# Per-sequence decode outputs of a retention stage: padded-query accumulation into rows, or transposed four-column outputs with one turn at the end

## The edit

The decode outputs are computed transposed. For each sequence the state itself (128x128) is the stationary operand and the 4 decayed query columns of that sequence are the moving one; a second matmul adds the within-chunk part with `v_s` (32x128, a copy of the decode tokens' values made by GpSimd) stationary and 4 columns of `attT_s` moving. The eight pairs write 8 x 4 columns of `ps[4]`, values down the partitions. VectorE copies the 128x32 result to `oT_s`, and TensorE transposes it, after `outputs(1)`, into the place where the block lay before. The zero-padded `qd_s`, its clearing on GpSimd and its multiply on VectorE are gone.

```diff
+        v_s = sb("v_s", [NS, P])
-        qd_s = sb("qd_s", [P, DB * (NS + DQ)])
-        qd_own = qd_s[:].rearrange("p (b x) -> p b x", b=DB)[:, :, 0:DQ]
+        oT_s = sb("oT_s", [P, NS])
...
 (sync)
-                    sp.wait_ge(k_dec, 2 * h + 2)
+                    sp.wait_ge(k_dec, 3 * h + 3)
...
 (gpsimd)
-            g.memset(qd_s[:], 0.0).then_inc(pl, 1)
...
                 g.tensor_tensor(kds[:], kr[0:NS, 8:9, :].broadcast_to([NS, DB, P]), cols[0:NS, 1:1 + DB].unsqueeze(2).broadcast_to([NS, DB, P]), ALU.mult).then_inc(k_dec, 1)
+
+                pool.wait_ge(os_mm, h)
+                g.tensor_copy(v_s[:], raw_v[0:NS, 8, :]).then_inc(k_dec, 1)
                 pool.wait_ge(var_ok, h + 1)
...
 (vector)
                 v.tensor_tensor(qd[:], qT[:], qdec[:], ALU.mult).then_inc(qd_ok, 1)
-                if h == 0:
-                    dve.wait_ge(pl, 5)
-                dve.wait_ge(os_mm, h)
-                v.tensor_tensor(qd_own, qT[:, S:S + NS].rearrange("p (b q) -> p b q", b=DB), qdec[:, S:S + NS].rearrange("p (b q) -> p b q", b=DB), ALU.mult).then_inc(qs_ok, 1)
...
+                dve.wait_ge(os_mm, h + 1)
+                v.tensor_copy(oT_s[:], ps[4][:, 64:64 + NS]).then_inc(os_ev, 1)
                 split(CH * h + 4)
                 for n in range(NT):
...
                     else:
-                        dve.wait_ge(os_mm, h + 1)
+                        dve.wait_ge(os_T, h + 1)
                         v.bn_stats(bst[0:NS, n, :], ps[4][0:NS, P:2 * P]).then_inc(dv, 1)
...
 (tensor)
-                pe.wait_ge(k_dec, h * 2 + 2)
-                pe.wait_ge(rv_in, 16 * h + 16)
+                pe.wait_ge(k_dec, h * 3 + 3)
                 pe.wait_ge(kv_ok, h * 8)
                 keys_values(0)
...
                 pe.wait_ge(qd_ok, h + 1)
-                pe.wait_ge(qs_ok, h + 1)
                 pe.wait_ge(head_in, 80 * h + 80)
-                out_s = ps[4][0:NS, P:2 * P]
-                t_.matmul(out_s, attT_s[:], raw_v[0:NS, 8, :], start=True, stop=False)
                 for b in range(DB):
-                    mm = t_.matmul(out_s, qd_s[:, NS * b:NS * (b + 1)], st_in[:, b, :], start=False, stop=b == DB - 1)
+                    out = ps[4][:, 64 + DQ * b:64 + DQ * (b + 1)]
+                    t_.matmul(out, st_in[:, b, :], qd[:, S + DQ * b:S + DQ * (b + 1)], start=True, stop=False)
+                    mm = t_.matmul(out, v_s[:], attT_s[:, DQ * b:DQ * (b + 1)], start=False, stop=True)
                 mm.then_inc(os_mm, 1)
...
                 outputs(1)
+                pe.wait_ge(os_ev, h + 1)
+                t_.transpose(ps[4][0:NS, P:2 * P], oT_s[:], ident[:]).then_inc(os_T, 1)
                 gates(h, 11, UNITS)
```

More of the change, by code:

```diff
@@ L843, in retention @@
         rq_in, rk_in, rv_in, head_in, pl, dv, q_rot, k_rot, k_dec, turned, ev, qd_ok, att_mm, att_ok, kv_mm, kv_ok, o_mm, \
-            os_mm, qs_ok, var_ok, rstd_ok, nb_ok, norm_ok, state_out, sto_ok, g_ev, sig_ok, srg_ok, \
+            os_mm, os_ev, os_T, var_ok, rstd_ok, nb_ok, norm_ok, state_out, sto_ok, g_ev, sig_ok, srg_ok, \
             r_turned, r_ev, r_out, gng_in, lat_in, lat_dv, lat_var, lat_rstd, ckv_ok, kr_ok, lat_out = [sem(n) for n in (
                 "rq_in rk_in rv_in head_in pl dv q_rot k_rot k_dec turned ev qd_ok att_mm att_ok kv_mm kv_ok o_mm "
-                "os_mm qs_ok var_ok rstd_ok nb_ok norm_ok state_out sto_ok g_ev sig_ok srg_ok "
+                "os_mm os_ev os_T var_ok rstd_ok nb_ok norm_ok state_out sto_ok g_ev sig_ok srg_ok "
                 "r_turned r_ev r_out gng_in lat_in lat_dv lat_var lat_rstd ckv_ok kr_ok lat_out").split()]
@@ L935, in _ @@
             g.memset(krp, 0.0).then_inc(pl, 1)
-            g.memset(qd_s[:], 0.0).then_inc(pl, 1)
             pool.wait_ge(rot_in, 16)
-            pool.wait_ge(pl, 5)
+            pool.wait_ge(pl, 4)
             cos, sin = rot[:, 0], rot[:, 1]
@@ L1029, in latents @@
                 dve.wait_ge(lat_dv, 6)
-                dve.wait_ge(pl, 5)
+                dve.wait_ge(pl, 4)
                 v.tensor_tensor(krp[:, :, NOPE:NOPE + HALF], t16[:, 0], t16[:, 1], ALU.subtract).then_inc(kr_ok, 1)
```

## What the kernel has to compute

```python
def step(S, xs):
    qc, kc, vc = xs
    att = jnp.einsum('bihd,bjhd->bhij', qc, kc) * dmask[None]
    o = (jnp.einsum('bhij,bjhv->bihv', att, vc)
         + jnp.einsum('bihd,bhdv->bihv', qc * q_dec[None, :, :, None], S))
    S = S * s_dec[None, :, None, None] + jnp.einsum('bjhd,bjhv->bhdv', kc * k_dec[None, :, :, None], vc)
    return S, o
...
def head_norm(o, g, dtype):          # on o of every token, over the 128 value columns
    mu = jnp.mean(o, axis=-1, keepdims=True)
    var = jnp.mean(jnp.square(o - mu), axis=-1, keepdims=True)
    n = (o - mu) * lax.rsqrt(var + LN_EPS)
```

## The kernel as it stood

| | |
|---|---|
| median of 3 runs | 2015.1 us (2012.2 to 2016.07) |
| the profiled execution | 2016.07 us, span 2014.3 us |
| TensorE matmul busy | 1862.6 us (92% of the span), 8692 instructions |
| TensorE weight load busy | 1271.0 us (63%) |
| VectorE, ScalarE, GpSimd busy | 701.2, 435.0, 374.9 us |
| from 190 to 500 us, where the retention lies | TensorE matmul busy 294.78 of 310 us, VectorE 121.85, ScalarE 65.40, GpSimd 74.61 |
| TensorE granted clock in the four parts of that stretch | 0.98, 1.00, 0.98, 1.00 |

### One profiled run, no edit

One profiled execution on the slowest core, in us unless ns is written; L12 is line 12 of the kernel. 1 busy time (PEld: TensorE's weight loads), 2 busy tenths in 40 slices (PEclk: granted clock), 3 DMA queues, 4 the chain that ended last, 5 costly groups with the idle time before them and its releaser, 6 DMA issues. The chain is left out here.

```text
span 2014.3 us, 24757 instructions
## 1 busy us (share of the span) xinstructions
PE 1862.6 (92%) x8692; PEld 1271.0 (63%) x8692; DVE 701.2 (35%) x1527; ACT 435.0 (22%) x873; POOL 374.9 (19%) x305
## 2 busy tenths in 40 slices
PE   8999899899888878899889989999999999999990
PEld 8999899899554545598776544444444444444440
DVE  3111442642264343564566622221222222122224
ACT  3111121221443332311221001111111111111114
POOL 0000330330200000000225712222222222222213
PEclk9999999999899998899998999999999999999995
DMA  6221633341312122354115179999999999999965
GB/s 222 85 84 45 176 101 118 126 125 66 116 28 67 33 63 86 132 192 148 52 63 225 33 254 351 383 377 382 369 369 367 361 376 360 374 365 366 347 185 200
DMA packets 142237, 411.64 MB, mean 204 GB/s; under 512 B 18644, under 2 KB 88308, under 8 KB 124548
## 3 DMA queue, kind: packets, MB, share of 16 engines
q1 hardware_dynamic: 117634, 319.77, 42.5%
q0 software_dynamic: 21504, 73.87, 14.0%
q10 hardware_dynamic: 3026, 17.04, 2.1%
HBM read 339.11 MB, written 73.96 MB: 205 GB/s over the span
## 5 line engine op out<-in xcount | busy, mean ns | idle before, releaser
L2266 PE MATMUL e_G<-wb,e_xT 128*128 128x512 f32 x1088 | 480.3, 594 | 0.3 <-ACT e_xT L2134 0.3
L2266 PEld LDWEIGHTS e_G<-wb,e_xT 128*128 128x128 f32 x1088 | 207.3, 191 | 261.4 <-issue 261.4
L2257 PE MATMUL e_Y<-mixT,e_aT 128*128 128x512 f32 x544 | 245.2, 593 | 1.9 <-ACT e_aT L2130 1.8
L2101 POOL DMA_INDIRECT d_base<-e_y_sb,e_s_idx x68 | 107.6, 1583 | 586.2 <-DMA d_base<-e_y_sb,e_s_idx 522.5
L2185 DVE TENSOR_TENSOR e_sig<-e_sig,e_G 128x256 f32<-128x256 f32 x68 | 28.7, 422 | 433.4 <-ACT e_sig L2126 433.4
L171 PE MATMUL ps<-w_hi,x_hi 128*128 128x244 f32 (+1 forms) x576 | 159.9, 278 | 8.5 <-DVE x_lo L210 8.5
L2257 PEld LDWEIGHTS e_Y<-mixT,e_aT 128*128 128x128 f32 x544 | 98.4, 190 | 100.6 <-issue 99.8
L1190 PE MATMUL gate_ps<-x_hi,gw_hi 128*128 128x352 f32 x464 | 152.6, 329 | 9.8 <-DVE r_srg L1001 9.7
L171 PE MATMUL ps<-w_hi,x_lo 128*128 128x244 f32 (+1 forms) x576 | 159.7, 277 | 0.0
L171 PE MATMUL ps<-w_lo,x_hi 128*128 128x244 f32 (+1 forms) x576 | 159.3, 277 | 0.0
L1190 PE MATMUL gate_ps<-x_hi,gw_lo 128*128 128x352 f32 x464 | 150.1, 323 | 0.0
(11 more groups left out here) (392 smaller groups left out, 2813.4 us busy)
## 6 DMA issues: line engine op xcount, KB each, us to landing
wb<-in_w_exp_gu SPq DMA_DIRECT2D x64, 2048.0 KB, 12.9
mixT<-in_w_exp_dn SPq DMA_DIRECT2D x68, 1024.0 KB, 6.9
gw_sb<-in_w_gate SPq DMA_DIRECT2D x20, 512.0 KB, 6.8
d_proj<-o_sb SPq DMA_DIRECT2D x8, 1098.0 KB, 6.7
d_gateT<-r_g_out ACTq DMA_DIRECT2D x16, 528.0 KB, 2.7
wb<-in_w_exp_gu ACTq DMA_DIRECT2D x4, 2048.0 KB, 15.9
w_sb<-in_w_in SPq DMA_DIRECT2D x7, 976.0 KB, 8.0
c_acc<-d_base SPq DMA_DIRECT2D x9, 512.0 KB, 8.4
```

The lines of the kernel that those rows point to most:

```text
L2101: g.indirect_dma_start(base, bass.IndirectOffsetOnAxis(ap=s_idx[s][:, 0:1], axis=0), y_sb[:, c, :], None, compute_op=ALU.add).then_inc(y_o ...
L2257: mm = t_.matmul(Y[q][:], aT[:, c, k, :], w_d[:, s, k, q * 512:(q + 1) * 512], start=k == 0, stop=k == 1)
L2266: mm = t_.matmul(G[c][:], xT[:, c, k, :], w_gu[s][:, :, k, :], start=k == 0, stop=k == KD - 1)
```

## Timing with the edit

Run time went up by 0.94%.

The changed kernel took 2032.26 us against 2013.65 us before (medians of four runs each), a ratio of 1.0094 with a 95% interval of 1.0068 to 1.0120: 18.6 us slower, between 13.7 and 24.2 us. The profiled execution after took 2027.33 us, the fastest of its kernel, with a span of 2025.5 us.

What follows compares the result with a forecast made beforehand. The prediction took TensorE to bound the retention stage; 2.4 us for the decode matmuls plus 0.3 us for the turn made 2.7 us a head, 10.8 us over four, so 2025 us, range 2018 to 2032 us.

Steps and rivals of the forecast that it cites:

- TensorE bounds the stage and nearly all moves the end: Retention stage: TensorE's matmuls are busy 294.78 of 310 us, so nearly all the change adds or removes there moves the end.
- a narrow moving operand doesn't cheapen a 128-column load: Decode matmuls: loads of 128 weight columns stay about 0.11 us apart with 4 moving columns; 32 make 3.5 us.
- each change of stationary shape costs extra: Decode matmuls, sixteen switches between 128*128 and 32*128: eight pairs at 0.57 us are 4.6 us, 2.4 us more than before.
- the turn at the end costs 0.3 us a head: Transpose closing each head's decode outputs: two more instructions, about 0.3 us, partly hidden where TensorE waits for VectorE.
- the sum took every row at 2.4 GHz: Total over four heads: 2.4 + 0.3 = 2.7 us a head, 10.8 us in all, so about 2025.5 us.

## Looking back

### Why the prediction was wrong in size

**The main cause.** The change made the kernel 18.6 us slower (2013.65 to 2032.26 us) through two costs on TensorE, which has little slack in the retention stage (its matmuls are busy 288.0 of 300.6 us there). About 11 us are the decode outputs themselves: 32 instructions that each load 128 weight columns took 4.9 us a head at full clock where 18 instructions took 2.2 us. About 7.6 us are the clock: at each of the four blocks of such instructions, late inside it or right behind it, it fell from 2.4 to 1.2 GHz, and for 3 to 7 us the matmuls there ran at about half speed. With the same 32 instructions spread among gate matmuls the clock stayed up behind the decode outputs and the stage ended at 527.6 us, against 535.2 us in one block and 516.5 us before the change.

**That TensorE bounds the stage and nearly all moves the end: right.** The longer block alone is (4.9 - 2.2) x 4 = 10.8 us, and with the same instructions spread and the clock kept up around them the stage ended 11.1 us later and the total was 10.6 us higher. TensorE's busy time from the stage's first to its last gate matmul says the same: 288.0 us before, 308.2 us after, 300.7 us spread, while its idle time was 12.6, 11.4 and 11.3 us.

**That a narrow moving operand doesn't cheapen a 128-column load: right.** With the within-chunk operands padded to 128 rows, so that all have one stationary shape, the 32 instructions took 3.5 us, 0.11 us each. The Trainium skill says in "TensorE: Matmul & The Clock Gate", section "LDWEIGHTS (loading the stationary operand)", that the time of a load goes by its columns and not its rows; the trace agrees, since loads of 32 rows and 128 columns took 181 to 184 ns at full clock, little under the 186 to 188 ns of those with 128 rows.

**That each change of stationary shape costs extra: right, somewhat too small.** The prediction put 4.6 us for the block, from one place in the old kernel (0.57 us for a pair); a pair took 0.63 us and the block 4.9 us, 1.3 us more over four heads. At that place the first load of the pair ran 0.43 us ahead of its matmul, so the 0.23 us read for the first two instructions held no change of shape:

```profile
658.18 0.19 PEld L724 LDWEIGHTS t_O<-t_ckvT,t_qlat 128*128 128x128 f32 x1 [0.24 <-issue]
...
658.61 0.30 PE L724 MATMUL t_O<-t_ckvT,t_qlat 128*128 128x32 f32 x2
```

With one shape two instructions took 0.22 us, with alternating shapes 0.31 us, and 0.42 us when they moved 128 columns. That fits a load that isn't hidden at a change of shape and waits for the columns moved before it, which no run shows by itself. "TensorEngine Tiling (Array Packing)" of the Trainium skill states, under "Key Properties", that changing the tiling mode drains TensorE. The trace agrees for 128*128 against 32*128, at about 0.09 us a change with 4 columns and 0.2 us with 128.

**That the turn at the end costs 0.3 us a head: too large, and small anyway.** It is one instruction in each head and not two. It shows a length of 0.27 us, but the gate matmul behind it starts 0.03 us after it: from the start of the last pair of output matmuls to the next gate matmul it is 0.25 us with the turn and 0.14 us without. So the turn took about 0.1 us a head. With the within-chunk part merged into one matmul, the turn and both copies still in, the whole stage ended only 2.5 us late.

**The step that failed: the sum took every row at 2.4 GHz.** The prediction priced the block from rows at full clock and ended at 2.7 us a head, 10.8 us in all, or 2025 us; its range ended at 2032 us, just under the measured 2032.3. It had no term for what the block does to the clock: that was put at nothing without a reason. The direction, slower, was forecast rightly. In the windows of 10 us that hold the falls at the blocks the granted clock was 0.70, 0.83, 0.66 and 0.83 (and 0.96 in the next window of the first), which is (0.30 + 0.04 + 0.17 + 0.34 + 0.17) x 10 = 10.2 us of full-speed time lost. Over the whole stage (210 us to its end), falls elsewhere included, the loss reckoned in this way was 3.4 us before, 15.3 us after and 6.8 us with the pairs spread; 15.3 - 6.8 = 8.5 us, near the 7.6 us by which the spread kernel's stage ended earlier. With a term of 7.6 us the forecast difference would have been 18.4 us, against 18.6 measured. That this fits so closely is in part luck, as the size of the falls differs between heads by a factor of two. But the falls are no matter of one execution: over the whole program the granted clock was 0.961 to 0.965 in the five executions of the changed kernel and 0.965 to 0.970 in the six of the spread one (0.965 to 0.972 in the kernel before).

**What makes the clock fall is settled only in part.** It fell with 4 moving columns and no shape changes (three of four heads, block of 3.5 us), and with 128 moving columns and shape changes (four of four); it fell in one head of four behind 2.15 us with 4 columns, and in none behind 2.2 us with 128 columns at 0.11 us apart. It did not fall when the same pairs stood between gate matmuls. So neither few columns nor shape changes are needed for a fall, and what the two have in common that brings it about is not shown. Length alone is not it either. In the kernel before, f32 matmuls of 128*128, 128*32 and 32*128 that stand together for 4.9 us, nearly all with 128 moving columns and with two changes of shape inside, were followed by none (granted clock 1.00 from 470 to 490 us):

```profile
470.60 1.05 PE L1228 MATMUL r_ps<-r_raw_v,r_kd 128*128 128x128 f32 x8
...
473.55 2.05 PE L1244 MATMUL r_ps<-r_raw_v,r_kds 32*128 32x128 f32 x16
475.52 0.43 PE L1190 MATMUL gate_ps<-x_hi,gw_hi 128*128 128x352 f32 x1
```

"TensorE: Matmul & The Clock Gate" of the Trainium skill, section "What's actually happening", describes throttling as the default state that activity releases. The spread run is in line with it, since the clock was 1.00 around pairs that stood between gate matmuls; but the profile's busy time did not tell the two cases apart: it showed 10.00 of 10 us in windows at 0.70 and at 1.00 alike.

### What to carry to other kernels

Counting moved columns misleads when a matmul is small. Here an f32 instruction took 0.11 us with 4 moving columns behind a load of 128, as it did with 128 moving columns behind a load of 32. So count instructions, take the price of one from a row with the same weight columns, and add what a change of the stationary shape costs (here 0.09 us with 4 moving columns). Then ask what a dense stretch of such work does to the clock of the matmuls behind it. If it can't be shortened, spread it between wide matmuls; here that gave back 7.6 us, and merging eight within-chunk matmuls into one gave back nearly everything (519.0 us at the stage's end against 535.2).

### What the runs showed of the hardware that was not expected

- Widening the moving operand from 4 to 128 columns did not keep the clock up. With alternating stationary shapes it made a block take 7.5 us in head 1 (336.04 to 343.51) instead of 4.9, and the fall began inside the block in all four heads, where with 4 columns it did so in two.
- TensorE's busy column was full (10.00 of 10 us) while the granted clock was 0.66. The length of a weight load (181 ns at full clock, 328 ns in a fall, for 32*128), or the distance between starts of equal matmuls (0.30 against 0.16 us), shows a fall that the busy time hides.
- A fall costs beyond the work that it follows: behind a block of 4.9 us in head 1, the matmuls from about 336 to 339 us, none of them part of the change, ran at half speed.
